# A streaming encoder step: two plain gate tiles per layer instead of four, and a seventh gate pair by half-size products

## The diff under test

NG goes from 4 to 2: each layer computes two gate tiles plainly instead of four, and the list of pairs gets a seventh pair of kind G (35 pairs per layer instead of 34). The loads, splits and scaling of the two dropped tiles go with them. The first pair's waits are also made finer: VectorE counts each low part of a T tile (16 per layer instead of 4), and M5, M6 and M4 of the first pair each wait for the last step of their own T tiles, where M5 waited for all. The order of the remaining work on every engine is kept.

```diff
@@ -50,7 +50,7 @@
 
 
 
-NG = 4
+NG = 2
 PAIRS = [(kind, m) for m in range(KT) for kind in "AB"] + [(kind, h) for h in range(HEADS) for kind in "VZK"] \
     + [("G", m) for m in range(NG // 2, KT)]
 NP = len(PAIRS)
@@ -534,14 +534,12 @@
                 load_rows(c)
             sp.dma_start(x1_t[0:DEC, 0:D], x_sample[0]).then_inc(rows_loaded[NCH], 16)
             load_unit(0, U_G + 1)
-            load_unit(0, U_G + 2)
             sp.wait_ge(x_cols_act, len(X_ACT))
             sp.wait_ge(x_cols_dve, len(X_DVE))
             for k in (0, 4, 1, 5, 2, 6, 3, 7):
                 sp.dma_start(x_keep[:, k, :], x[:, k, :]).then_inc(x_stored[k], 16)
                 if k == 5:
                     load_xs(0, 0)
-            load_unit(0, U_G + 3)
 
             for l in range(LAYERS):
                 last_pair = l * NP + NP - 1
@@ -975,7 +973,6 @@
                             split_high(0, U_G + 1)
                     for c in range(4, NCH + 1):
                         square_rows(c)
-                    split_high(0, U_G + 2)
                 scale_xs(l, 0)
                 copy_rstd(l)
                 if l:
@@ -985,8 +982,6 @@
                     high_t(l, 0)
                     scale_xs(l, 1)
                 gate_first(l, 0)
-                if l == 0:
-                    split_high(0, U_G + 3)
                 high_t(l, 1)
                 scale_xs(l, 2)
                 gate_first(l, 1)
@@ -1205,8 +1200,7 @@
                 dve.wait_ge(t_added, 16 * l + 4 * k + 4)
                 for order, i in enumerate((T1_, T3_, T2_, T4_)):
                     dve.wait_ge(t_high, 16 * l + 4 * k + order + 1)
-                    r = tt(t_lo[i][:, k, :], t_raw[i][:, k, :], t_hi[i][:, k, :].bitcast(F32), ALU.subtract)
-                r.then_inc(t_ready, 1)
+                    tt(t_lo[i][:, k, :], t_raw[i][:, k, :], t_hi[i][:, k, :].bitcast(F32), ALU.subtract).then_inc(t_ready, 1)
 
             def gate_first(l, i):
 
@@ -1397,7 +1391,6 @@
                         if k == 6:
                             split_low(0, U_G + 1)
                     row_means()
-                    split_low(0, U_G + 2)
 
                     for k in range(KT):
                         dve.wait_ge(x_stored[k], 16)
@@ -1412,10 +1405,10 @@
                     if l == 0 and k == 0:
                         gate_first(l, 0)
                         low_t(l, 0)
-                        split_low(0, U_G + 3)
                     else:
                         low_t(l, k)
-                        gate_first(l, k)
+                        if k < NG:
+                            gate_first(l, k)
                 for j in (M3, M7, M4):
                     low_w(l, 0, j)
                 for n in range(NP):
@@ -1747,10 +1740,13 @@
                 pe.wait_ge(s_low_pool, 4 * g + 2)
                 product(l, n, M2)
                 pe.wait_ge(s_low_pool, 4 * g + 3)
-                pe.wait_ge(t_ready, 4 * (l + 1))
+                if n == 0:
+                    pe.wait_ge(t_ready, 16 * l + 12 + 1)
                 product(l, n, M5)
                 pe.wait_ge(s_low_pool, 4 * g + 4)
                 pe.wait_ge(snapped, 4 * g + 1)
+                if n == 0:
+                    pe.wait_ge(t_ready, 16 * l + 12 + 3)
                 product(l, n, M6)
                 pe.wait_ge(s_low_dve, 3 * g + 1)
                 pe.wait_ge(snapped, 4 * g + 2)
@@ -1761,6 +1757,8 @@
                 pe.wait_ge(s_low_dve, 3 * g + 3)
                 if g:
                     pe.wait_ge(combined, 4 * g)
+                if n == 0:
+                    pe.wait_ge(t_ready, 16 * l + 12 + 4)
                 product(l, n, M4)
 
             def row_tile(u, slot_, k, tiles, split, count):
```

## The program it belongs to

```python
def mixer_layer(x, conv_buf, s_prev, pos, g, w_in, conv_w, w_a, w_r, w_o, log_gamma):
    h = rmsnorm(x, g)
    p = h @ w_in                       # (1088, 1024) @ (1024, 9216)
    hc, b, c, z_a, q, k, v, z_r, g_a, g_r = jnp.split(p, split_at, axis=-1)
    ...                                # short convolution -> a, retention -> r
    merged = jax.nn.sigmoid(g_a) * a + jax.nn.sigmoid(g_r) * r
    return x + merged @ w_o, new_buf, s_new
```

## The kernel as it stood

| | before |
|---|---|
| time, median of 3 | 2273.88 us (2273.49 to 2274.26) |
| time of the profiled execution | 2274.18 us |
| its span | 2272.4 us |
| PE busy | 2259.3 us (99%) |
| DVE busy | 1377.1 us (61%) |
| POOL busy | 888.1 us (39%) |
| ACT busy | 875.9 us (39%) |
| granted PE clock | 0.999 |

### Its profile

How to read it: one execution, slowest core, us unless ns; L and a number is a source line. 1 busy time by engine, 2 the same in 40 slices (tenths; PEclk the granted TensorE clock), 3 DMA queues, 4 the chain that set the end, 5 groups by cost and what they waited for, 6 DMA issues and landing times.

```text
span 2272.4 us, 40631 instructions
## 1 busy us (share of the span) xinstructions
PE 2259.3 (99%) x16996; PEld 2238.2 (98%) x16996; DVE 1377.1 (61%) x1483; ACT 875.9 (39%) x1375; POOL 888.1 (39%) x595
## 2 busy tenths in 40 slices
PE   8999999999999999999999999999999999999999
PEld 8999999999999999999999999999999999999998
DVE  6777767565663565643476776774566636566434
ACT  7433333344443443322244333334334444333133
POOL 0665566556655300000046556654665551000000
PEclk9999999999999999999999999999999999999999
DMA  8322222334432565643452221223343326656444
GB/s 300 90 76 66 60 64 67 105 100 132 135 119 94 203 242 170 206 151 124 135 174 76 66 67 57 67 74 117 118 135 119 103 88 243 221 197 202 125 153 135
DMA packets 260519, 294.06 MB, mean 129 GB/s; under 512 B 9032, under 2 KB 218224, under 8 KB 260336
## 3 DMA queue, kind: packets, MB, share of 16 engines
q1 hardware_dynamic: 260176, 291.40, 39.4%
q10 hardware_dynamic: 160, 0.05, 0.0%
HBM read 206.84 MB, written 84.57 MB: 128 GB/s over the span
## 4 chain that ended last, share of the span: by engine, by line
PE 94%; issue 2%; DVE 2%; POOL 1%; ACT 1%; DMA 1%; SPq 0%; POOLq 0%; DVEq 0%; ACTq 0%
PE ps L1731 62%; PE ps L1773 21%; PE ps L1994 3%; PE ps L1782 1%; PE ps L1781 1%; PE ps L1780 1%; PE ps L1822 1%; PE ps L1877 1%; PE ps L1811 1%; PE ps L1720 1%; PE ps L1694 1%; POOL s_lo L719 1%; DMA xs<-x_keep 0%; PE ps L1646 0%; DVE t_lo L1208 0%
## 5 line engine op out<-in xcount | busy, mean ns | idle before, releaser
L1731 PE MATMUL ps<-t_lo,s_hi 128*128 128x288 f32 x3808 | 783.7, 287 | 0.0
L1731 PE MATMUL ps<-t_hi,s_lo 128*128 128x288 f32 x3808 | 780.4, 286 | 0.0
L1731 PE MATMUL ps<-t_hi,s_hi 128*128 128x288 f32 x3808 | 775.5, 285 | 1.4 <-ACT snap L874 1.2
L1731 PEld LDWEIGHTS ps<-t_hi,s_hi 128*128 128x128 f32 x3808 | 581.3, 188 | 2.0 <-issue 1.6
L1731 PEld LDWEIGHTS ps<-t_hi,s_lo 128*128 128x128 f32 x3808 | 581.7, 188 | 0.0
L1731 PEld LDWEIGHTS ps<-t_lo,s_hi 128*128 128x128 f32 x3808 | 579.6, 188 | 0.0
L1243 DVE TENSOR_TENSOR e<-ps,snap 128x544 f32<-128x544 f32 x272 | 195.7, 722 | 497.7 <-PE ps L1731 378.9
L719 POOL TENSOR_TENSOR s_lo<-w_pair,s_hi 128x512 fp32r<-128x512 f32 x136 | 231.7, 1704 | 325.3 <-ACT s_hi L864 325.3
L874 ACT ACTIVATE snap<-ps 128x544 f32<-128x544 f32 x272 | 169.1, 622 | 418.6 <-PE ps L1731 418.2
L864 ACT ACTIVATE s_hi<-w_pair 128x512 fp32r<-128x512 f32 x204 | 127.4, 627 | 160.9 <-PE ps L1731 160.8
L730 POOL TENSOR_TENSOR sA<-w_pair 128x512 f32<-128x512 f32 x68 | 89.5, 1317 | 222.5 <-DVE s_lo L1231 210.9
(11 more groups left out here) (259 smaller groups left out, 3798.8 us busy)
## 6 DMA issues: line engine op xcount, KB each, us to landing
w_pair<-in_w_in_dram SPq DMA_DIRECT2D x136, 512.0 KB, 5.0
w_raw<-in_w_o_dram SPq DMA_DIRECT2D x24, 512.0 KB, 5.1
xs<-x_keep SPq DMA_DIRECT2D x16, 544.0 KB, 5.9
prod_keep<-e SPq DMA_DIRECT2D x16, 544.0 KB, 2.7
v_keep<-e SPq DMA_DIRECT2D x16, 544.0 KB, 7.1
z_keep<-e SPq DMA_DIRECT2D x16, 544.0 KB, 3.6
prod_raw<-prod_keep SPq DMA_DIRECT2D x16, 544.0 KB, 6.7
vT<-v_keep SPq DMA_DIRECT2D x16, 544.0 KB, 7.4
```

Source lines behind the costliest of these rows:

```text
L1731: i = mm(region(r)[:, at_:at_ + n], s[j][:, k, :], b[operand][:, k, at_:at_ + n], start=(FRESH[j] and k == 0 and t == 0), stop=(k == 3 and ...
```

## A guess before measuring

The prediction took TensorE, busy almost without a gap, as the bound where the change acts. It summed -6.8 (matmuls) + 25 (new idle) - 1 (idle already there) to about +17 us, giving 2291 us, range 2282 to 2299.

## Timing with the edit

Run time went up by 1.3%.

The changed kernel took 2303.78 us (median of 4 runs, 2302.70 to 2306.70) beside 2274.07 us: a ratio of 1.013, 95% interval 1.0117 to 1.0143, or 29.7 us slower. The prediction was 2291 us (2282 to 2299): the direction was right, the size was not, and the time lies outside the range.

What follows compares the result with a forecast made beforehand.

Steps and rivals of the forecast that it cites:

- Matmul work saved, 6.8 us: On TensorE, per layer two plain tiles (24.20 us) are traded for a pair (about 20.8 us): 2 x 3.4 = 6.8 us saved.
- The tiles in front cover preparation, so idle time opens: Before the first pair: plain tiles cover building T1 to T4 and split weights; new idle of 14.5 and 10.5 us.
- how far the chain would move up: First pair: M6's copy moves to about 69 (layer 0) and 1183.5 us (layer 1), against about 54.5 and 1173 cleanly.
- small idle time: TensorE's existing idle of 1.1 us, said to be contained in the new idle; entered in the sum as -1.
- The lighter DMA queue: Ahead of the T steps, which waited 3.81 us for x's store: said to help pull the chains forward; no separate size.
- Fewer weight splits: Preparation of the first pair: removed splits and their contention pull the chains forward; no separate size.
- The order of ScalarE's work: First weights' high parts stand behind three of four T steps (61.30, 1178.85); M6's copy came at 78.69 and 1197.12.
- The finer waits on T: First pair's waits on T tiles: said to help little, because weights and copy bind too; no size.

## Afterwards

### Why the direction was right and the size was wrong

**The main cause.** The two plain tiles that were taken away had been hiding preparation of the first pair. VectorE builds the combined inputs T1 to T4 in four steps, and ScalarE and GpSimd then finish the pair's weights; behind these ScalarE copies the first product (M1) out, and the fourth product in order (M6) waits for that copy. With two tiles fewer, TensorE was done with the plain tiles at 45 us instead of 69 us in layer 0, but VectorE's fourth step ended at 70.2 us instead of 71.1. With the seventh pair left out, two tiles fewer per layer were worth 11.0 us in all, of 48.4 us of matmuls; the added pair costs 20.3 us per layer. That is 2 x 20.3 - 11.0 = 29.7 us, the whole loss. The traces of before and after give the same by another way: M6 came only 3.3 and 9.5 us earlier within its layer, and behind it the layers are 20.8 and 20.5 us longer. Lengthening the T steps by two VectorE operations each made the kernel 11.6 us slower, giving their operations one input tensor instead of two made it 13.6 us faster, and in layer 0 the copy that M6 waits for moved by 5.9 and 7.9 us as the last high part of T moved by 6.0 and 7.0: the chain through VectorE has no slack.

**Matmul work saved, 6.8 us.** Right: a pair was put at 20.8 us and costs 20.3, against 24.2 us for two tiles. It is the saving that the idle time outweighs.

**The tiles in front cover preparation, so idle time opens.** Right. TensorE's waits in the first pair went from 1.1 us in layer 0 and under 1 us in layer 1 to 19.1 and 11.9 us.

**The step that failed: how far the chain would move up.** The prediction added 25 us of new idle time, because it put M6's copy at about 69 us in layer 0 and 1183.5 us in layer 1 (by the clock of the kernel before). It came at 75.43 us, and at 1205.15 us in a layer that began 17.5 us later, so at 1187.6: 6.4 and 4.1 us later than estimated, which makes the 25 us 35.5. These 10.5 us are most of the 12.8 us that the time was off. Another 1 us was taken off in the sum for small idle time that M6's old position already contained, and the profiled execution was 1.1 us faster than the median. No row stood behind the two estimated positions; the direction was reasoned, the size was a guess. In layer 0 two supposed reliefs did not come:

- The lighter DMA queue was to let the T steps start earlier. They started at 40.49 us; before, at 40.31. A load of half a megabyte less ahead of the stores of x changed nothing there.
- Fewer weight splits were to end the contention. A VectorE operation of a T step took 0.78 us when GpSimd was quiet and 1.80 us when GpSimd ran. But in layer 0 the dropped splits had been ScalarE's and VectorE's, not GpSimd's. GpSimd's work on the first pair's weights still falls into the fourth step: two of its combining operations were long before, three after, and its low parts took 3.74 us instead of 2.63. A split and a scaling, about 3.1 us, left VectorE's stretch of the four steps, and longer operations put about 2.1 us back. The Trainium skill, GPSIMD Engine Reference, section 1, says that GpSimd shares its SBUF interfaces with VectorE and contends with instructions that have two SBUF inputs; the trace agrees, 1.80 against 0.78 us.

In layer 1 the dropped splits were GpSimd's and did leave the second step, whose low parts went from 5.82 to 2.63 us; M6 moved by 9.5 us there, against 3.3 in layer 0.

**The order of ScalarE's work.** The prediction named it beside VectorE. Making the high parts of the first four products' weights two T steps earlier started M1 11.4 us earlier in layer 0 and made the kernel only about 2 us faster (2301.54 us): the contention moved into the second and third steps, the fourth ended later, and M5 then waited for T itself. So that order is not the loss. An order in which the copy goes ahead of the last three weight parts was not tried; M1 is done at about 67.5 us and the copy comes at 75.43, but in the kernel after only M6's own wait, 2.6 and 2.5 us, could come back by it.

**The clock, left out of the sum.** After 16.5 us without work TensorE ran M1 at a granted clock of 0.50, its lower level: its 24 matmuls took from 61.73 to 67.31 us, 5.6 us against the 3.0 us that 24 take at the steady rate of 8 a us. The Trainium skill, TensorE: Matmul & The Clock Gate, section "What's actually happening", says that the array's clock is gated by how busy it has been; the trace agrees, 1.00 before the gap and 0.50 behind it. With small transposes put on TensorE ahead of the first pair, so that it did not rest there, M1 still began at 0.50 in layer 0, but M1 and M2 ran at 1.00 in layer 1. M6 started at 76.02 instead of 76.13 us and, in layer 1, 51.2 us into the layer as without them: in the kernel after, a slow M1 is absorbed in M6's wait. Behind M6 its profiled execution lost nothing to the clock, since the layers are longer there by 20.8 and 20.5 us, a pair's matmuls. Where M6 itself met 0.50, with the transposes, 2.5 and 1.5 us were lost behind it. Whether that is the reason why the other executions of the kernel after took 1 to 4 us longer than the profiled one, at mean clocks of 0.991 to 0.993 instead of 0.994, is not shown.

**The finer waits on T.** They were expected to help little. In the kernel after no wait of TensorE ends with a T tile, since M1's weights and M6's copy bind. The last low part of T ended at 70.20 us and M5 began at 70.40, so the coarse wait would hardly have held it either; a run with the coarse waits put back was not made.

### What to carry to other kernels

Work on the bounding engine that runs ahead of a new phase can be what hides that phase's preparation. Before trading it for something cheaper, find when the preparation ends if nothing waits for TensorE: the saving is limited to the part of the front by which that chain moves. And a contention that is removed from one place has to be looked for in the next, as long as the other engine has the same work to do.

### What was not expected of the hardware

With the transposes ahead of the first pair, layer 0's M1 met a clock of 0.50 after transposes at 1.00 and 2.58 us without work, and M6 met 0.50 after 3.18 us without work; in the kernel after, M6 met 1.00 after M2, M5 and 2.59 us without work. With the longer T steps M6 began at 0.50 in layer 0 after 3.17 us without work, and at 1.00 in layer 1 after 3.16 us, where it fell to 0.50 about 0.8 us later. So the length of the rest alone did not decide it in these runs.

A VectorE operation on 128x544 float32 elements with one tensor input took 0.50 us, where those with two took 0.72 to 0.78 us; beside GpSimd it was slowed as well, to 1.52 us. The Trainium skill, VectorE: DVE Perf Modes, section "The perf-mode tier table", lists float32 `tensor_scalar` at twice the rate of `tensor_tensor`; the trace agrees in direction, 0.50 against 0.72 us.
